# A two-layer sampler trunk on one core: modulation products first in the opening, experts' rows ahead of the later weights, a fourth held expert unit

### Which function is being tuned?

```python
def adaln(c, w, b): ...            # modulation: silu(c) @ ada_w + ada_b, six rows of 1024 each layer

def moe_experts(xt, expert_id, weight, w_gate, w_up, w_down):
    ...
        return (jax.nn.silu(xb @ w_gate[e]) * (xb @ w_up[e])) @ w_down[e]
    ...

def trunk_layer(x, l, mod, P, cache):
    sh1, sc1, g1, sh2, sc2, g2 = mod
    h = rmsnorm(x, P['norm1_g'][l]) * (1 + sc1) + sh1
    if l % 2 == 0:
        out, new = even_mixer(h, l // 2, P, cache)
    else:
        out, new = odd_mixer(h, l // 2, P, cache)
    x = x + g1 * out
    h = rmsnorm(x, P['norm2_g'][l]) * (1 + sc2) + sh2
    x = x + g2 * hier_moe(h, l, P)
    return x, new
```

### What does the change do?

Opening: TensorE multiplies modulation units 0 and 1 before it turns the rows of x, then turns the columns of the first pair, then takes units 2 and 3. The turned rows have six banks, and the first dense products wait for the turned and modulated tile they read, no longer for all. ScalarE takes the exponential of the condition and the squares before it issues the loads of the biases. Output stage: ScalarE issues the loads of `gate` and no longer SyncE. Experts: one more unit, gate of expert 28, is held; it is loaded at the start of the experts' stage, ahead of the ring. To make room for it the working tiles of the stage lie in hT and those of the router in the fourth place. The last four loads of the ring in layer 0's experts' stage (units that the odd stage uses) are issued in `stage_odd`, behind the loads of the experts' rows and of the tables. Combine: the four products that spread the gate count one by one, and VectorE waits for each alone.

```diff
-HELD = N_EXP // 2
+HELD = ((N_EXP // 2, 0), (N_EXP // 2, 1), (N_EXP // 2, 2), (N_EXP - 4, 0))
+N_EARLY = 3
...
+LATER = 4
...
-N_RING_UNITS = 3 * (N_EXP - 1)
+N_RING_UNITS = 3 * N_EXP - len(HELD)
...
@@ Opening.load
-        for l in range(2):
-            act.dma_start(T.bias_columns[:, l], ...)
...
         act.wait_ge(self.cond_in.sem, self.cond_in.at(32))
         act.activation(self.silu[:, 1], self.silu[:, 0], ACT.Exp, scale=-1.0)...
+
+    def load_biases(self, act):
+        for l in range(2):
+            act.dma_start(T.bias_columns[:, l], ...)
...
@@ stage_output
         @block.sync
         def _(sp):
-            for g in range(2):
-                sp.dma_start(gate[:, g, :], spread(T.mod_dram[l, g, 2 * D:3 * D])).then_inc(gate_in[g].sem, gate_in[g].adds(16))
...
         @block.scalar
         def _(act):
+            for g in range(2):
+                act.dma_start(gate[:, g, :], spread(T.mod_dram[l, g, 2 * D:3 * D])).then_inc(gate_in[g].sem, gate_in[g].adds(16))
...
@@ stage_even, scalar
             for t in range(NT):
-                if t >= 1:
-                    act.wait_ge(squares.sem, squares.at(t))
-                act.activation(hT[:, 0:KC, 0:P], T.x[:, t, :]...
+                act.activation(hT[:, :, t * P:(t + 1) * P], T.x[:, t, :]...
-            act.wait_ge(squares.sem, squares.at(NT))
+            opening.load_biases(act)
+            opening.scalar(act, 0, 2)
             gates.load(act)
...
-            opening.scalar(act)
+            opening.scalar(act, 2, EARLY)
...
@@ stage_even, vector
-                if t == 0:
-                    dve.wait_ge(squares.sem, squares.at(NT))
...
@@ stage_even, tensor
             pe.wait_ge(opening.const_in.sem, opening.const_in.at(16))
+            opening.tensor(pe, 0, 2)
             turns_x.tensor(pe)
-            opening.tensor(pe)
-            turns_x.wait_all(pe)
+            opening.turn_columns(pe, 0)
+            opening.tensor(pe, 2, EARLY)
+            opening.turn_columns(pe, 1)
             for e in range(AHEAD):
+                if e < NT:
+                    for g in (2 * e, 2 * e + 1):
+                        turns_x.wait_copied(pe, g)
                 dense_product(pe, e, range(KC))
...
@@ Combine
-        ins.then_inc(self.gate_spread.sem, self.gate_spread.adds(1))
+                T.nc.tensor.matmul(...).then_inc(self.gate_spread.sem, self.gate_spread.adds(1))
...
-            if t == 0 and a == 0:
-                dve.wait_ge(self.gate_spread.sem, self.gate_spread.at(1))
+            if t < 2:
+                dve.wait_ge(self.gate_spread.sem, self.gate_spread.at(2 * t + a + 1))
...
@@ stage_odd, sync (behind combine.load and the tables)
-            T.load_ahead(sp, units[0], units[-1] + 1)
+            T.load_ahead(sp, units[0] - LATER, units[-1] + 1)
...
@@ stage_experts
-        x_in, xT = plan.x_in, sb("xT", [P, 2, 2 * KC * P // 4])
-        sig, hid, hidT = sb("sig", [P, 2, FF // 2]), sb("hid", [P, 2, FF // 2]), sb("hidT", [P, FF // 2])
-        y = sb("y", [P, 2, HALF])
+        x_in, hidT = plan.x_in, sb("hidT", [P, FF // 2])
+        free = hT[:, :, :].rearrange("p c t -> p (c t)")
+        xT, y = (free[:, n * D:(n + 1) * D]...
+        sig, hid = (free[:, 2 * D + n * FF:2 * D + (n + 1) * FF]...
...
         @block.sync
         def _(sp):
-            T.load_ahead(sp, first, first + N_RING_UNITS)
+            for n, (e, part) in enumerate(HELD[N_EARLY:], N_EARLY):
+                sp.dma_start(plan.held_unit(n), T.expert_source(l, e, part)).then_inc(plan.held_in.sem, plan.held_in.adds(16))
+            T.load_ahead(sp, first, first + N_RING_UNITS - (LATER if l == 0 else 0))
```

More of the change, by code:

```diff
@@ L215, in expert_order @@
             order.append((e - 1, 2))
-    return [unit for unit in order if unit[0] != HELD]
+    return [unit for unit in order if unit not in HELD]
 EXPERT_AT = {unit: n for n, unit in enumerate(expert_order())}
@@ L360, with __init__ @@
     BANKS = 2
-    def __init__(self, T, groups, banks=BANKS, name="turned", base=0):
-        self.T, self.groups, self.BANKS, self.base = T, groups, banks, base
+    def __init__(self, T, groups, banks=BANKS, name="turned", base=0, places=None):
+        self.T, self.groups, self.BANKS = T, groups, banks
+        self.places = places or [base + n for n in range(banks)]
         self.done = T.counter(name)
@@ L367, in bank @@
     def bank(self, g):
-        return self.T.ps[:, self.base + g % self.BANKS, :]
+        return self.T.ps[:, self.places[g % self.BANKS], :]
     def tensor(self, pe, first=0, end=None):
@@ L514, in load @@
         act.dma_start(T.const[:, :], I["const"][:, 0:N_KEPT]).then_inc(self.const_in.sem, self.const_in.adds(16))
+        act.wait_ge(self.cond_in.sem, self.cond_in.at(32))
+        act.activation(self.silu[:, 1], self.silu[:, 0], ACT.Exp, scale=-1.0).then_inc(self.exp.sem, self.exp.adds(1))
+    def load_biases(self, act):
+        T, I = self.T, self.T.I
         for l in range(2):
@@ L520, in load @@
                     self.bias_in.sem, self.bias_in.adds(16))
-        act.wait_ge(self.cond_in.sem, self.cond_in.at(32))
-        act.activation(self.silu[:, 1], self.silu[:, 0], ACT.Exp, scale=-1.0).then_inc(self.exp.sem, self.exp.adds(1))
     def vector(self, dve):
@@ L533, in vector, with tensor @@
         v.tensor_tensor(T.cond[:, :, 0:2].rearrange("p c g -> p g c"), self.silu[:, 0], e, ALU.mult).then_inc(made.sem, made.adds(1))
[L535 to L538, removed]
+    def tensor(self, pe, first, end):
+        T = self.T
+        if first == 0:
+            pe.wait_ge(self.made.sem, self.made.at(4))
+        for n in range(first, end):
             pe.wait_ge(T.landing(n), T.landed_at(n))
@@ L542, in tensor, with turn_columns, scalar @@
             mod_products(T, pe, n, 6, range(KC)).then_inc(T.unit_used.sem, T.unit_used.adds(1))
[L543 to L551, removed]
+    def turn_columns(self, pe, q):
+        T, nc = self.T, self.T.nc
+        pe.wait_ge(self.copied.sem, self.copied.at(2 * q + 2))
+        for c in range(KC):
+            ins = nc.tensor.matmul(T.ps[:, 7, 16 * q + 2 * c:16 * q + 2 * c + 2], self.rows[:, q, c::KC], T.c("sum4"),
+                                   start=True, stop=True)
+        ins.then_inc(self.product.sem, self.product.adds(1))
+    def scalar(self, act, first, end):
         T = self.T
-        for n in range(EARLY):
+        for n in range(first, end):
             act.wait_ge(T.unit_used.sem, T.used_at(n))
@@ L1051, in stage_even @@
         turns_x = Turns(T, [([h[:, t % 2, c::KC] for c in range(4 * k, 4 * k + 4)], hT[:, 4 * k:4 * k + 4, t * P:(t + 1) * P],
-                             (T.counter("rows"), t + 1) if k == 0 else None) for t in range(NT) for k in range(2)], 6)
+                             (T.counter("rows"), t + 1) if k == 0 else None) for t in range(NT) for k in range(2)], 6, places=(4, 5, 2, 3, 0, 1))
         modulated = Modulated(T, 0, 0)
@@ L1153, in _ @@
             for t in range(NT):
-                if t >= 1:
-                    act.wait_ge(squares.sem, squares.at(t))
-                act.activation(hT[:, 0:KC, 0:P], T.x[:, t, :].rearrange("p (c n) -> p c n", c=KC),
+                act.activation(hT[:, :, t * P:(t + 1) * P], T.x[:, t, :].rearrange("p (c n) -> p c n", c=KC),
                                ACT.Square, accum_out=stat[:, 0, t:t + 1]).then_inc(squares.sem, squares.adds(1))
-            act.wait_ge(squares.sem, squares.at(NT))
+            opening.load_biases(act)
+            opening.scalar(act, 0, 2)
             gates.load(act)
@@ L1638, in spread_gate @@
             for n in range(2):
-                ins = T.nc.tensor.matmul(T.ps[:, self.banks[g][n], :], T.c("ident", 2)[:, g:g + 1].broadcast_to([2, P]),
-                                         self.gate_row[:, n * HALF:(n + 1) * HALF], start=True, stop=True)
-        ins.then_inc(self.gate_spread.sem, self.gate_spread.adds(1))
+                T.nc.tensor.matmul(T.ps[:, self.banks[g][n], :], T.c("ident", 2)[:, g:g + 1].broadcast_to([2, P]),
+                                   self.gate_row[:, n * HALF:(n + 1) * HALF], start=True, stop=True).then_inc(
+                                       self.gate_spread.sem, self.gate_spread.adds(1))
     def weigh(self, act, t):
@@ L2083, in stage_router @@
         sb = lambda name, shape: T.sb(ctx, f"r{l}_" + name, shape)
-        rows = sb("rows", [P, 2 * NT, HALF])
+        rows = plan.held[:, N_EARLY, 0:2 * NT * HALF].rearrange("p (n d) -> p n d", n=2 * NT)
         logit = sb("logit", [P, NT, R])
@@ L2095, in stage_router @@
         r, base, q, row, blk, tmp = (sb(n, [P, 2 * NT]) for n in ("rk", "base", "q", "row", "blk", "tmp"))
-        row_hot, blk_hot = sb("row_hot", [P, 2 * NT, 2 * BLK]), sb("blk_hot", [P, 2 * NT, N_BLK])
+        row_hot = plan.held[:, N_EARLY, 2 * NT * HALF:2 * NT * (HALF + 2 * BLK)].rearrange("p (n b) -> p n b", n=2 * NT)
+        blk_hot = sb("blk_hot", [P, 2 * NT, N_BLK])
         marks = sb("marks", [P, 2 * NT, 2, N_BLK])
```

(44 more changed lines are left out.)

### What does the profiler show before the change?

How to read it: one execution, slowest core, us unless ns; L and a number is a source line. 1 busy time by engine, 2 the same in 40 slices (tenths; PEclk the granted TensorE clock), 3 DMA queues, 4 the chain that set the end, 5 groups by cost and what they waited for, 6 DMA issues and landing times. The chain is left out here.

```text
span 1692.5 us, 19564 instructions
## 1 busy us (share of the span) xinstructions
PE 1369.9 (81%) x8144; PEld 755.0 (45%) x8144; DVE 517.3 (31%) x999; ACT 280.9 (17%) x690; POOL 201.2 (12%) x221
## 2 busy tenths in 40 slices
PE   5899988858977789777828978997798778977783
PEld 3544544444544454444404446654444444544441
DVE  0161223462312222222213365525222212322223
ACT  1122324221100010000012213412010000100001
POOL 0020010101210111111001141000111111110100
PEclk9899999878999999999968988998899999999996
DMA  9626658868999999999991122016699999999993
GB/s 340 253 102 210 222 186 317 325 236 306 423 424 424 424 425 423 425 422 424 391 368 54 63 100 52 1 29 252 273 422 425 424 424 425 422 425 424 424 395 135
DMA packets 113185, 517.79 MB, mean 306 GB/s; under 512 B 37280, under 2 KB 43104, under 8 KB 88520
## 3 DMA queue, kind: packets, MB, share of 16 engines
q1 hardware_dynamic: 85800, 494.66, 72.4%
q0 software_dynamic: 10752, 13.48, 2.3%
q10 hardware_dynamic: 16544, 8.38, 1.7%
HBM read 514.26 MB, written 23.15 MB: 318 GB/s over the span
## 5 line engine op out<-in xcount | busy, mean ns | idle before, releaser
L2371 PE MATMUL ps<-ring,e_xT 128*64 128x256 f32 x3968 | 480.2, 395 | 105.8 <-DMA ring<-in_moe_w_gate 53.0
L2371 PEld LDWEIGHTS ps<-ring,e_xT 128*64 128x64 f32 x3968 | 295.8, 137 | 310.7 <-issue 106.0
L2385 PE MATMUL ps<-ring,e_hidT 128*64 128x512 f32 x992 | 226.5, 597 | 43.9 <-DMA ring<-in_moe_w_down 43.4
L2429 POOL DMA_INDIRECT expert_rows<-e_y,table x64 | 64.7, 1011 | 767.2 <-DVE e_y L2544 767.2
L2385 PEld LDWEIGHTS ps<-ring,e_hidT 128*64 128x64 f32 x992 | 74.8, 136 | 155.5 <-issue 108.1
L2544 DVE COPY e_y<-ps 128x512 f32<-128x512 f32 x64 | 44.3, 692 | 299.6 <-PE ps L2385 299.6
L1126 PE MATMUL ps<-ring,hT 128*128 128x512 f32 (+1 forms) x288 | 120.9, 576 | 5.0 <-ACT hT L337 5.0
L2552 DVE RECIPROCAL e_sig<-e_sig 128x256 f32<-128x256 f32 x64 | 112.2, 1753 | 2.2
L2550 DVE TENSOR_SCALAR e_sig<-e_sig 128x256 f32<-128x256 f32 x64 | 18.9, 295 | 303.9 <-ACT e_sig L2511 303.9
L2511 ACT ACTIVATE e_sig<-ps 128x256 f32<-128x256 f32 x64 | 24.6, 384 | 523.8 <-PE ps L2371 523.8
L1126 PEld LDWEIGHTS ps<-ring,hT 128*128 128x128 f32 x288 | 54.9, 195 | 62.4 <-issue 55.2
(11 more groups left out here) (333 smaller groups left out, 1235.7 us busy)
## 6 DMA issues: line engine op xcount, KB each, us to landing
ring<-in_moe_w_gate SPq DMA_DIRECT2D x62, 2048.0 KB, 26.8
ring<-in_moe_w_up SPq DMA_DIRECT2D x62, 2048.0 KB, 26.9
ring<-in_moe_w_down SPq DMA_DIRECT2D x62, 2048.0 KB, 27.0
ring<-in_ada_w SPq DMA_DIRECT2D x24, 2048.0 KB, 12.0
ring<-in_even_w_in SPq DMA_DIRECT2D x5, 2048.0 KB, 18.6
ring<-in_odd_w_in SPq DMA_DIRECT2D x3, 2048.0 KB, 27.0
ring<-in_even_w_out SPq DMA_DIRECT2D x2, 2048.0 KB, 12.7
held<-in_moe_w_gate SPq DMA_DIRECT2D x2, 2048.0 KB, 9.0
```

The lines of the kernel that those rows point to most:

```text
L2371: ins = nc.tensor.matmul(T.ps[f * BLK:(f + 1) * BLK, bank, 0:FF // 2].rearrange("p (q b) -> p q b", b=2), mine, weights[:, c, f], start=(c ...
L2385: ins = nc.tensor.matmul(T.ps[n * BLK:(n + 1) * BLK, bank, :], mine, weights[:, j, n * HALF:(n + 1) * HALF], start=(j == 0), stop=(j == FC ...
L2429: nc.gpsimd.indirect_dma_start(out=T.y_dram, out_offset=plan.targets(done), in_=y[:, done % 2, :], in_offset=None, bounds_check=4 * TOK - ...
```

### What were the times without the change?

| | us |
|---|---|
| time, median of 2 runs (lowest to highest) | 1694.57 (1693.25 to 1695.89) |
| the profiled execution, its own time | 1694.3 |
| its span | 1692.5 |
| PE busy | 1369.9 (81%) |
| DMA of the weights (the hardware queue q1, 494.66 MB) | 72.4% of the 16 engines' span |
| longest mean rate in the 40 slices | 425 GB/s |
| VectorE's wait before its first sum of layer 0's output stage, ended by the load of `gate` (view of that tile) | 7.2 |
| `gate` from issue to landing, least, median, most of 4 | 4.2, 7.6, 10.8 |

### What did the forecast say?

DMA was taken to stay the bound within the experts' stages, at some 424 GB/s, 4.95 us a unit. Gains of 16 + 5 + 3 + 3.5 + 5 = 32.5 us gave 1662 us, range 1654 to 1674.

### Faster or slower?

New time over old: 0.9867, so faster.

The changed kernel takes 1672.85 us (median of 2 runs, 1672.56 to 1673.14) against 1694.57 us: the ratio is 0.9867, with a 95% interval of 0.985 to 0.9883, so 1.3% faster and 21.7 us less. Forecast were 1662 us, 32.5 us less. The profiled execution has a span of 1671.3 us, 21.2 us less than before.

The account below looks back on a forecast made before the run.

Parts of the forecast that it names:

- the boundary of the layers: Between layer 0's last scatter and the odd stage: rows no longer behind later units, scatter landing sooner; 16 us, the largest term.
- the opening: Before the first dense product: waiting by tile and starting products before the turns; 5 us.
- the last sum: At the kernel's end: its first gate multiply, 3.25 us late, no longer starts late; 3 us.
- moving the load of `gate`: Output stages: VectorE's wait of 7.2 us for `gate` loses about half; 3.5 us.
- the fourth held unit: Experts' start: its load fills 4.95 us of almost idle DMA (385 to 393) in each layer; 5 us net for both.
- a shorter wait for the rows: Odd stage's start: first row weighed 16 us after being asked for, behind later units; gives back about 12 us.
- an earlier landing of the scatter: End of layer 0's experts: the last scatter, with only two units beside it, lands some 4 us sooner.
- The 4.2 us taken for that step from the last stage: From asking for rows to the first weighing in the last stage, with no units queued: 4.2 us against 16.
- The deferred units cost nothing: Odd stage: the four deferred units load in the 35 us before their first use, at no cost.
- waiting tile by tile: Opening: the first dense product no longer waits 4.97 us for all modulated tiles; saves 3 us.
- modulation products started before the turns of x: Opening: products start before the turns, which stand idle until 17.58; saves another 2 us.
- the gather comes 2 to 3 us later: Experts' start: the first gather, running beside the held unit's load, comes an estimated 2 to 3 us later.

### Why was the prediction right in direction, and its gain half too large?

The prediction gave 1662 us (1654 to 1674): 16 us at the boundary of the layers, 5 in the opening, 3 in the last sum, 3.5 from moving the load of `gate`, 5 from the fourth held unit. The time is 1672.85 us, inside the range by 1.15 us. The largest term was right; two others came to nothing, one was helped by chance, and only the width of the range covers that.

**The main cause: four later weight units, about 8 MB, are no longer loaded at the moment when layer 0's results are read back.** Putting only this part back in the changed kernel took it from 1672.85 to 1687.76 us, 14.9 of its 21.7 us; adding only this part to the kernel before gave 9.9 us (1684.11 against 1693.97). The boundary from the last scatter of layer 0's results to the odd stage's first dense product went from 48.2 to 32.4 us, 15.8 us, where 16 were forecast: 12 as a shorter wait for the rows (12.2 found) and 4 as an earlier landing of the scatter (2.7 found in the time to the next stage's first load, 0.9 in a wait for the gate's products). The 4.2 us taken for that step from the last stage counted from an earlier, smaller load; from the load of the rows it is 3.9 us there, and 3.8 us came of it here. With the four units put back it was 47.3 us. With the deferral alone on the kernel before it was 35.5 us: 12.7 less than before, and 3.1 more than in the changed kernel, because VectorE then waits 3.20 us for all four products that spread the gate. Counting them one by one matters here only once the rows come early, and the prediction had it for the end of the kernel only. Why the time gained 9.9 us with the deferral alone, where its profile shows 12.7 at this place, is open.

**The mechanism there holds, but the order in the queue is not all of it.** The prediction said that the rows wait behind the later units, and in one queue they do: the first comes after 16 us, the next ones 1.3 to 1.4 us apart. With the units left where they were and the rows in another queue, so that they stood behind no unit, the kernel took 1687.52 us, the same as the 1687.76 us with all in one queue. The first rows did come sooner (8.6 instead of 15.9 us after they were asked for), but then each load of 512 KB took 3.5 to 4 us instead of 1.35 us. The DMA engines were full in both: their shares were 1.01 to 1.06 from 852 to 884 us in the kernel before, and 0.98 to 1.07 from 852 to 880 us with the second queue. The Trainium skill, "DMA: Bandwidth & Descriptors", section "Issuing engines are not separate DMA queues", says that DMAs of all issuing engines run on the same 16 DMA engines and interleave. This run agrees, with its 3.5 to 4 us against 1.35.

**The deferred units cost nothing**, as said: from the odd stage's first dense product to the start of the next router it was 266.3 us before (900.90 to 1167.17) and 266.4 us after (882.17 to 1148.61), and on both pages of the profile TensorE has 0.0 us of idle time before those products.

**The opening: 5 us forecast, 4.6 found in the two profiles, and about 3 that can be trusted.** The forecast was 3 us for waiting tile by tile and 2 us for modulation products started before the turns of x. The first is there: the wait before the first dense product was 4.95 and 4.97 us in the two profiles with the old opening and 2.16 or 2.17 us in all six with the new one, 2.8 us less. The second is in doubt: the products start at 15.53 and not 22.55, but the next group waits 2.26 us for its weights at 21.44, and the first two groups of 16 take 3.64 and 3.22 us where they took 1.92 each. The first dense product started at 48.93 and 46.94 us with the old opening and at 43.0 to 46.0 with the new one. Much of the spread hangs on the last group of 16 modulation products before it, which takes 3.64 us where the granted clock is 0.50 and 1.92 us where it is 0.94 or more. It took 3.64 us in the profile before (48.93) and 1.92 us in the profile after (44.34). Where it took 3.64 us with either opening the gain is 2.9 us (48.93 to 46.03), where it took 1.92 us it is 3.2 us on average (46.94 to 43.8). So an estimated 1.5 of the 4.6 us are chance.

**The last sum: 3 forecast, 3.3 found.** VectorE's wait of 3.25 us for all four gate products is gone, and the time from the last scatter to the end of the span is 29.7 and 29.9 us in the two profiles without separate counts, 26.5 to 26.9 in those with them.

**The load of `gate`: 3.5 forecast, nothing found.** The failing step is that VectorE's wait of 7.2 us for it "loses about half" when ScalarE issues the load. The wait was 6.9 us instead of 7.2; with the load put back in SyncE's queue it was 6.5 us and the kernel took 1672.82 us. The DMA share was 0.99 in that stretch (315 to 325 us of the kernel before, 418 GB/s), and as with the rows a queue of its own bought no transfer time.

**The fourth held unit: 5 forecast, none found.** This is the largest miss. The step that the load fills the idle stretch of the DMA engines from 385 to 393 us was wrong. That stretch begins only when the first gather has landed, and the load ran ahead of it, from 377 to 385, beside the gather; the idle stretch stayed. And the step that the gather comes 2 to 3 us later was mis-sized. Beside the 2 MB load it lands after 7.9 us in layer 0 and 7.7 in layer 1, where it took 3.3 and 3.0: 4.6 and 4.8 us late. In layer 0 ScalarE's eight loads of modulation parts then take 11.0 us to issue instead of 4.6, and its copy of the turned tokens, behind them, waits another 1.2 us. So the ring's first slot comes free 5.7 and 5.5 us later after the stage's start, against 5.0 and 5.4 us that one unit less in the ring gives back. Two runs show it. Without the unit the kernel took 1672.71 us, the same. With the unit asked for only after the first gather had landed, it took 1663.13 us, 9.7 us less: the unit's transfer is then really in idle time, and the gather is at 3.2 us. So the forecast's idea that a held unit saves its 4.95 us in each layer was right, and where the kernel put the load undid it.

**A small loss that was not forecast**: the routers' stages end 1.0 and 0.6 us later after their start. It is not shown to come from the change. In layer 0 the stage took 23.0 and 23.2 us in the two profiles with the old router and 23.2 to 24.0 with the new one; in layer 1 the old router too took 24.9 and 25.4 us, the new one 25.2 to 25.6.

The two profiles' differences add up: -4.6 for the opening, -0.1 up to the router (the 0.3 of `gate` among it), +1.0 in the router, +0.7 in the experts of layer 0, -15.8 at the boundary, +0.8 in the rest of layer 1 up to its first gather, +0.1 in its experts, -3.3 in the last sum: -21.2 us. Forecast were 16 + 5 + 3 + 3.5 + 5 = 32.5 us. The two terms that vanished (8.5 us) and the routers (1.6 us) are nearly all of the difference. No run takes the opening, the last sum or the router apart; for these three only the profiles speak.

### What carries over to other kernels?

Loads that run ahead past a stage's end compete with the small loads that open the next stage; hold them back until those are issued, and don't expect a second queue to do it (here holding back was worth 14.9 us, the second queue nothing). When a load is meant for an idle gap of the DMA engines, see which small transfer the gap begins behind, and ask for the load only when that one has landed (9.7 us here). After taking away a long wait, look for the one just behind it, as the gate's products were here for 3 us. And when two profiles are compared stage by stage, look at a third before a difference of 1 or 2 us is believed: the same opening ended anywhere from 43.0 to 46.0 us.

### What did the runs show of the hardware that was not expected?

- A gather of one expert's tokens took 2.9 to 3.3 us from issue to first use with no weight load beside it, and 7.7 to 8.2 us (four kernels, both layers) beside one load of 2 MB (4.95 us at 424 GB/s) issued 0.8 us earlier. The delay is nearly the whole of the other transfer, though the gather goes through another queue.
- Beside what was left of 8 MB of units, with tables behind them, in the other hardware queue, a load of 512 KB took 3.5 to 4 us instead of 1.35 us: 130 to 150 GB/s of the some 390 that the DMA engines moved, about a third. The Trainium skill, "DMA: Bandwidth & Descriptors", section "Queues, rings and completion order", has each DMA engine take turns between its queues, packet by packet. The slower but steady pace fits taking turns; the runs don't show the packets, nor why the share is a third.
- The issue itself was slower beside a large load: the same eight small loads by ScalarE took 4.6 us to issue in the four profiles without the held unit's load at the stage's start, and 10.9 to 11.2 us in the four with it.
